# First stage joined to the attention block, z stores from the accumulators, sooner loads, and low halves on GpSimd

### What is the reference?

```python
def project_in(x, g_norm, w_in, pos):
    h = rmsnorm(x, g_norm)
    z = h @ w_in                      # (rows, 1024) @ (1024, 6656)
    qa, ka, va, qb, kb, vb, gb, gate_a, gate_b = jnp.split(z, _IN_CUTS, axis=-1)
    ...

def attend(q, k, v, bias, valid=None):
    s = jnp.einsum('bqhd,bkhd->bhqk', q, k).astype(F32) * (HEAD_DIM_A ** -0.5) + bias[None]
    ...
    p = jax.nn.softmax(s, axis=-1)
    return jnp.einsum('bhqk,bkhd->bqhd', p.astype(v.dtype), v)

att = band_attention_prompt(qa, ka, va, rel_bias[i])     # own chunk + 8 before, chunks of 64
ret, s_new = retention_prompt(qb, kb, vb, log_g)         # state carried from chunk to chunk
xp = xp + merge_out(att, ret, gb, ga, gbt, ...)
xp = channel_and_ple(xp, ...)                            # hierarchical MoE and embedding
```

### Which lines change?

1. `stage_a` becomes part of the block of attention; what it shares with attention is in a new class `FirstStage`. Attention's engines wait for the single stores and evictions they need. The semaphores of the first stage are given back in attention's tenth step.
2. In the first stage, the second tile's square, mean and normed halves come before the loop, its spread product after the second projection of tile 0; the second tile's loads are issued between the weight loads, and the bias loads are spread over four tiles.
3. Finished z panels of three of the four forms are written into the accumulators U and W and stored from there, with a semaphore for each pair of tiles; only form T1 uses the two staging buffers.
4. In prompt attention GpSimd forms the low halves of the hosted weights and the first three differences T2, T4 and T3; VectorE did both.
5. Retention's q and k rows of tile t + 2 are loaded before tile t's slots, its v rows after them as before; the first two cache keys of the sample attention are loaded inside retention's last slots, where the stores of the states are issued one slot sooner.

```diff
@@ -275,17 +275,25 @@
             at += n
         self.first = first + [at]
         self.slot_of = [next(n for n in range(len(SLOTS)) if i < self.first[n + 1]) for i in range(at)]
-        self.outs, self.stores, self.keeper, self.before = [], {}, {}, {}
-        total, last = 0, {}
+        self.outs, self.stores, self.keeper, self.before, self.settled = [], {}, {}, {}, {}
+        total, last, count, spare = 0, {}, [0] * (PAIRS + 2), 0
         for u, (g, f, j) in enumerate(PRODUCTS):
             total += 2 if f == 4 and j < PAIRS else 1
             self.outs.append(total)
             self.before[u] = last.get(j)
             last[j] = u
-            if (f in (1, 4, 5, 6) and j < PAIRS) or (j == PAIRS and f in (1, 6)):
-                self.stores[u] = len(self.stores)
+            stores = (f in (1, 4, 5, 6) and j < PAIRS) or (j == PAIRS and f in (1, 6))
+            if stores:
+                lane = j if j < PAIRS and f != 4 else PAIRS + spare % 2
+                spare += lane >= PAIRS
+                self.settled[u] = lane, count[lane]
+                count[lane] += 1
+                self.stores[u] = lane, count[lane]
                 n = {1: 0, 5: 0, 4: 1, 6: 1}[f]
                 self.keeper[2 * j + (f in (4, 5)) if j < PAIRS else NT - 1, 2 * g + n] = self.stores[u]
+            elif f in (0, 3) and j < PAIRS:
+                self.settled[u] = j, count[j]
+        self.all_stored = [(sem, 16 * n) for sem, n in zip(self.z_stored, count)]
         self.form_first = {}
         for u, (g, f, j) in enumerate(PRODUCTS):
...
@@ -350,11 +358,12 @@
 
     def store(self, sp, u):
         g, f, j = PRODUCTS[u]
-        n = self.stores[u]
+        lane, _ = self.stores[u]
         t = NT - 1 if j == PAIRS else 2 * j + (f in (4, 5))
         p = 2 * g + (f in (4, 6))
         sp.wait_ge(self.z_out, self.outs[u] if f != 4 else self.outs[u] - 1)
-        sp.dma_start(self.c.z[t, :, p * BANK:(p + 1) * BANK], self.zs[:, n % 2]).then_inc(self.z_stored[n % 2], 16)
+        src = self.zs[:, lane - PAIRS] if lane >= PAIRS else self.U[:, j] if f == 6 else self.W[:, j]
+        sp.dma_start(self.c.z[t, :, p * BANK:(p + 1) * BANK], src).then_inc(self.z_stored[lane], 16)
 
...
-    def split_lo(self, dve, q, piece):
+    def split_lo(self, eng, q, piece, op=None, taken_over=False):
         g, f = divmod(q, len(FORMS))
         name = FORMS[f]
         n = self.buffer[g][name]
-        dve.wait_ge(self.hi_ready, 4 * q + piece + 1)
-        dve.wait_ge(self.mixed, 4 * g + {"11": 1, "21": 3, "T2": 3, "T3": 4, "T1": 2, "T4": 3, "22": 4}[name])
-        self.c.nc.vector.tensor_tensor(self.raw_x[n][:, piece], self.raw[n][:, piece], self.high_f[q % 2][:, piece], ALU.subtract).then_inc(
+        eng.wait_ge(self.hi_ready, 4 * q + piece + 1)
+        if taken_over:
+            eng.wait_ge(self.lo_ready, 4 * q + piece)
+        eng.wait_ge(self.mixed, 4 * g + {"11": 1, "21": 3, "T2": 3, "T3": 4, "T1": 2, "T4": 3, "22": 4}[name])
+        (op or self.c.nc.vector.tensor_tensor)(self.raw_x[n][:, piece], self.raw[n][:, piece], self.high_f[q % 2][:, piece], ALU.subtract).then_inc(
             self.lo_ready, 1)
 
     def splits_hi(self, act, slot):
         for q, piece in self.pieces.get(slot, []):
             self.split_hi(act, q, piece)
 
-    def splits_lo(self, dve, slot):
+    def splits_lo(self, eng, slot, op=None):
         for q, piece in self.pieces.get(slot, []):
-            self.split_lo(dve, q, piece)
+            self.split_lo(eng, q, piece, op, (q, piece) in (self.pieces[0][0], self.pieces[SLOT_R][0]))
 
...
     def evict(self, dve, u):
 
@@ -413,12 +424,14 @@
         dve.wait_ge(self.unit_done, u + 1)
         if self.before[u] is not None:
             dve.wait_ge(self.z_out, self.outs[self.before[u]])
+        if u in self.settled:
+            lane, n = self.settled[u]
+            if n:
+                dve.wait_ge(self.z_stored[lane], 16 * n)
+        U, W = (self.V, None) if sample else (self.U[:, j], self.W[:, j])
         if u in self.stores:
-            n = self.stores[u]
-            if n >= 2:
-                dve.wait_ge(self.z_stored[n % 2], 16 * (n // 2))
-            z = self.zs[:, n % 2]
-        U, W = (self.V, None) if sample else (self.U[:, j], self.W[:, j])
+            lane = self.stores[u][0]
+            z = self.zs[:, lane - PAIRS] if lane >= PAIRS else U if f == 6 else W
         if f == 0:
             V.tensor_copy(U, bank).then_inc(self.z_out, 1)
         elif f == 1:
...
+class FirstStage:
+
+
+    def __init__(self, c):
+        self.c = c
+        s = self.stage = Stage(c.nc, "a")
+        c.stages.append(s)
+        self.hx_stored, self.k_stored, self.qT_stored, self.v_stored = s.dmas("hx_stored", "k_stored", "qT_stored", "v_stored")
+        self.ssq_ready, self.q_out, self.k_out, self.v_out, self.qT_done, self.qT_out, self.kT_out = s.counters(
+            "ssq_ready", "q_out", "k_out", "v_out", "qT_done", "qT_out", "kT_out")
+        self.sum_lo_stored = [c.sem(f"a_sum_lo_stored{n}") for n in range(4)]
+        self.sum_hi_stored = [c.sem(f"a_sum_hi_stored{n}") for n in range(2)]
+
+    def sums_stored(self, sp):
+        for m in range(4):
+            sp.wait_ge(self.sum_lo_stored[m], 16 * 4)
+        for m in range(2):
+            sp.wait_ge(self.sum_hi_stored[m], 16 * 8)
+
+    def stored(self, sp):
+        for stored in (self.hx_stored, self.k_stored, self.v_stored, self.qT_stored):
+            sp.wait_ge(*stored(NT - 1, 0))
+            sp.wait_ge(*stored(NT - 2, 1))
+        sp.wait_ge(self.c.consts_in, 32)
...
+        for n in range(3):
+            load_weights(n)
+        load_x(1)
+        load_weights(3)
+        load_xT(1)
+        for n in range(4, 6):
+            load_weights(n)
+        sp.dma_start(table, c.i["rel_reversed"]).then_inc(table_in, 16)
...
+            if t == 2:
+                sp.wait_ge(skew_stored, 16)
+            if 2 <= t < 6:
+                for n in (2 * t - 4, 2 * t - 3):
+                    sp.dma_start(c.bias[n:P:8], bass.AP(tensor=c.skew.tensor, offset=P - 1 - n, ap=[
+                        [SKEW - 8, DEC_S], [DEC_S * SKEW, HA], [1, NKB * P]])).then_inc(bias_in, 16)
...
+        square(0)
+        weights_hi(0)
+        hi(0)
+        for n in range(1, 6):
+            if n == 4:
+                square(1)
+            weights_hi(n)
+        hi(1)
...
+        for t in range(NT):
+            if t and t + 1 < NT:
+                square(t + 1)
+            act.wait_ge(*proj_done(t, 1))
+            act.wait_ge(*qT_done(t - 1))
+            nc.scalar.activation(q, ps[:, 2, :], ACT.Copy).then_inc(*q_out.inc)
...
+        for n in range(1, 6):
+            weights_lo(n)
+            if n == 4:
+                mean_square(1)
+                diagonal(1)
+        normalized(1)
+        lo(1)
+        for t in range(NT):
+            if t and t + 1 < NT:
+                mean_square(t + 1)
+                diagonal(t + 1)
+                normalized(t + 1)
+                lo(t + 1)
...
+        for t in range(NT):
+            project(t, 0)
+            if t and t + 1 < NT:
+                spread_root(t + 1)
+            project(t, 1)
+            if t == 0:
+                spread_root(1)
+            project(t, 2)
...
@@ -948,14 +990,20 @@
 
         def load_q(t):
             sp.wait_ge(*s_done(t - 2))
+            if t < 2:
+                sp.wait_ge(*A.qT_stored(t, t % 2))
             sp.dma_start(qT[:, t % 2].rearrange("p f n -> p (f n)"), row(c.qT, t)).then_inc(*q_in.inc(t % 2))
 
+        A.sums_stored(sp)
         load_q(0)
         load_q(1)
+        A.stored(sp)
         for r, (t, f) in enumerate(pairs):
             if r and f == 0 and t + 1 < PT:
                 load_q(t + 1)
             for n in (2 * r, 2 * r + 1):
+                if n == 8:
+                    sp.wait_ge(*A.qT_done(NT - 1))
                 if 8 <= n < 16:
                     sp.dma_start(c.bias_e[(n - 8) * DEC_S:(n - 7) * DEC_S, :], bass.AP(
                         tensor=c.skew.tensor, offset=(n - 8) * DEC_S * SKEW + (NKB * P - 1) - PAST, ap=[[SKEW - 1, DEC_S], [1, PAST + DEC_S]])).then_inc(
@@ -966,13 +1014,23 @@
                     sp.dma_start(c.y[(NE + n - 16) * P:(NE + n - 15) * P, :], zeros).then_inc(c.y_zeroed, 16)
             H.sync(sp, r)
             if r == len(pairs) - 2:
-                c.retention.load_rows(sp, 0)
+                c.retention.load_qk(sp, 0)
+                c.retention.load_v(sp, 0)
 
     @block.gpsimd
     def _(pool):
+        pool.wait_ge(*A.ssq_ready(NT - 1))
+        pool.wait_ge(c.bias_ready, 2)
         nc.gpsimd.memset(zeros, 0.0).then_inc(zeroed, 1)
-        give_back(c, *past)
+        for name in ("T2", "T4", "T3"):
+            H.mix(pool, nc.gpsimd.tensor_tensor, 0, name)
         for r in range(len(pairs)):
+            if r == 10:
+                pool.wait_ge(c.y_zeroed, 16)
+                for passed in (s_done, max_ready, p_ready):
+                    pool.wait_ge(*passed(1, 1))
```

(221 more changed lines are left out.)

318 lines of the change are left out of this document (61 added, 257 removed).

### Where does the old version spend its time?

The page is one execution under the profiler, slowest core; times in us unless marked ns, Lnnn a source line. Parts: engine busy times, 40 slices in busy tenths (PEclk is TensorE's granted clock), DMA queues, the critical chain, the costliest instruction groups (busy, mean ns, idle before and its releaser), DMA issues. The chain is left out here.

```text
span 2014.2 us, 26565 instructions
## 1 busy us (share of the span) xinstructions
PE 1833.9 (91%) x9302; PEld 1491.1 (74%) x9302; DVE 1348.5 (67%) x1733; ACT 839.1 (42%) x1051; POOL 294.6 (15%) x248
## 2 busy tenths in 40 slices
PE   5997899998978888879999998899999999999698
PEld 4876677766766776657788887678888888888486
DVE  5342676677667568545644633689888989888684
ACT  4221233433310010023422212477778787777442
POOL 1120011011033124000222100200000000000220
PEclk9999899999989898989999998899999999999899
DMA  8767578745756766589433634789999999998862
GB/s 264 229 249 256 195 267 281 249 158 170 254 168 213 259 246 204 191 301 362 180 123 115 222 115 160 297 330 397 390 403 395 403 397 403 398 397 328 292 202 80
DMA packets 142689, 530.91 MB, mean 264 GB/s; under 512 B 20608, under 2 KB 32008, under 8 KB 128008
## 3 DMA queue, kind: packets, MB, share of 16 engines
q1 hardware_dynamic: 132816, 503.66, 68.4%
q0 software_dynamic: 7200, 18.88, 2.7%
q10 hardware_dynamic: 2584, 7.21, 1.0%
HBM read 431.78 MB, written 105.25 MB: 267 GB/s over the span
## 5 line engine op out<-in xcount | busy, mean ns | idle before, releaser
L161 PE MATMUL psum<-host_w_rounded,host_x_rounded 128*128 128x512 f32 x640 | 270.3, 422 | 70.7 <-DVE arena L437 18.9
L2762 DVE TENSOR_TENSOR expert_w_rounded<-arena,expert_w_rounded 128x2048 fp32r<-128x2048 f32 x126 | 283.2, 2289 | 36.6 <-ACT expert_w_rounded L2697 34.6
L162 PE MATMUL psum<-host_w_rounded,host_x_rounded 128*128 128x512 f32 x640 | 257.8, 403 | 0.0
L163 PE MATMUL psum<-host_w_rounded,host_x_rounded 128*128 128x512 f32 x640 | 257.7, 403 | 0.0
L162 PE MATMUL psum<-expert_w_rounded,expert_x_rounded 128*128 128x512 f32 x640 | 250.2, 391 | 0.0
L2697 ACT ACTIVATE expert_w_rounded<-arena 128x2048 fp32r<-128x2048 f32 x126 | 233.9, 1911 | 0.5 <-ACT arena L2416 0.5
L161 PEld LDWEIGHTS psum<-host_w_rounded,host_x_rounded 128*128 128x128 f32 x640 | 125.8, 197 | 109.7 <-issue 78.6
L161 PE MATMUL psum<-expert_w_rounded,expert_x_rounded 128*128 128x512 f32 x504 | 202.1, 401 | 0.0
L163 PE MATMUL psum<-expert_w_rounded,expert_x_rounded 128*128 128x512 f32 x504 | 197.1, 391 | 0.0
L389 ACT ACTIVATE host_w_rounded<-arena 128x512 fp32r<-128x512 f32 x140 | 78.5, 619 | 280.0 <-PE psum L163 274.9
L163 PEld LDWEIGHTS psum<-host_w_rounded,host_x_rounded 128*128 128x128 f32 x640 | 125.1, 196 | 28.1
(11 more groups left out here) (309 smaller groups left out, 3629.6 us busy)
## 6 DMA issues: line engine op xcount, KB each, us to landing
arena<-w_gate_e SPq DMA_DIRECT2D x32, 2048.0 KB, 15.1
arena<-w_up_e SPq DMA_DIRECT2D x32, 2048.0 KB, 15.6
arena<-w_down_e SPq DMA_DIRECT2D x32, 2048.0 KB, 14.1
host_x_rounded<-hx_scratch SPq DMA_DIRECT2D x80, 512.0 KB, 4.7
host_x_rounded<-sx_scratch SPq DMA_DIRECT2D x80, 512.0 KB, 4.3
arena<-w_in SPq DMA_DIRECT2D x26, 1024.0 KB, 8.4
y_scratch<-arena SPq DMA_DIRECT2D x49, 512.0 KB, 12.2
z_scratch<-arena SPq DMA_DIRECT2D x90, 256.0 KB, 4.7
```

The source lines that it names most:

```text
L161: nc.tensor.matmul(out, x_hi, w_hi, start=first, stop=False)
L162: nc.tensor.matmul(out, x_hi, w_lo, start=False, stop=False)
L163: return nc.tensor.matmul(out, x_lo, w_hi, start=False, stop=last)
L2762: nc.vector.tensor_tensor(c.exact(raw), raw, c.high(his[0 if last_down(n, e) else n][:, half, :]), ALU.subtract).then_inc(*w_lo_ready[n].inc)
```

### How fast was the old version?

| | |
|---|---|
| median of 3 runs | 2015.12 us (2012.57 to 2020.1) |
| the profiled execution's own time | 2016.02 us |
| its span in the profile | 2014.2 us |
| mean granted TensorE clock | 0.962 of full speed |
| PE busy | 1833.9 us (91%) |
| DVE busy | 1348.5 us (67%) |
| ACT busy | 839.1 us (42%) |
| POOL busy | 294.6 us (15%) |
| DMA | 530.91 MB, 264 GB/s on average |

### What did the forecast say?

The prediction took TensorE to bound the kernel where the change acts, so its waits could be won: 7 + 8 + 10 + 15 - 2 is 38 us, giving 1977 us, 8 times in 10 between 1960 and 1999.

### Did it help?

Change in run time: -2.6%.

The kernel after takes 1960.45 us (median of 4 runs, 1957.92 to 1964.35) against 2013.84 us: the ratio of the means is 0.9741, with a 95% interval from 0.9697 to 0.9785. The profiled execution took 1961.13 us with a span of 1959.3 us.

What follows compares the result with a forecast made beforehand.

Steps and rivals of the forecast that it cites:

- First tile: First stage: TensorE's 7.21 us wait before the second tile's diagonal product goes and the clock returns sooner; 7 us.
- Block boundary: Into attention: of the 13.9 us wait for its q load, still queued behind the hosted weights, 8 us go.
- Cache keys: Sample attention: of the 12.2 us wait for cache keys, asked for two slots earlier, 10 us go.
- Evictions and low halves: Retention and attention: about 15 us of TensorE's waits for evictions end; GpSimd's low halves and first differences cost 2 us.
- The way to slower: Attention: GpSimd delays low halves, each of 17 form changes costs TensorE 3 us, 51 us more; 2028 us; slower: 0.04.

### Why was the prediction right, and where its terms were not?

The forecast, faster by 38 us, was right in direction, and the time fell into its range of 1960 to 1999 us by 0.45 us. That is luck in part: three terms of 25 us in sum came to about 5 us, the fourth (13 us) to 24.3 us, and 24.5 us came in retention, mostly from a part of the change that had no term. The main cause of the measured outcome is that VectorE, which works in order, no longer held TensorE up in attention and retention. In attention 23.1 us went, because finished panels are stored from the accumulators and because GpSimd forms the low halves; with both put back 22.4 us returned. VectorE's waits for z stores there fell from 31.4 to 2.2 us. In retention 24.5 us went, mostly because its q and k rows are loaded sooner, ahead of a tile's slots; with these loads put back 20.9 us returned.

- **First tile, 7 us predicted, 1.6 us came.** The prediction took TensorE's wait of 7.21 us before the second tile's diagonal product as saved. The wait did end (0.51 us), but that was the step that failed: the chain to the third tile did not come sooner. TensorE was ready for the third tile at 44.2 us instead of 52.0 us, while VectorE formed that tile's diagonal at 52.8 us instead of 50.2 us, so TensorE got a new wait of 8.91 us. A part of it comes from the same move: it let the bias table's spread to memory go out at 35.52 us instead of 28.78 us, beside the stores of the sums, and ScalarE waited 8.62 us for one of these before the third tile's square. With the spread issued sooner, TensorE's wait was 5.59 us and the first stage ended at 183.9 instead of 189.4 us.
- **Block boundary, 8 us predicted, 3.8 us came.** The reason was right, the size was not: TensorE waits 10.1 us for the q load behind the hosted weights, where it waited 13.9 us.
- **Cache keys, 10 us predicted, nothing came.** TensorE's wait of 12.2 us for the keys became waits of 4.9 and 7.3 us, 12.2 us again, and with the keys loaded as before the kernel took 1959.29 us against 1960.45 us. What failed was to price a load by its own wait alone. The next instructions of VectorE wait for the q rows and for the stores of four states; the trace before shows VectorE in the same place waiting 13.1 us for the q rows. With the q rows loaded sooner VectorE still waited 11.4 us, for those stores. Whether storing the states sooner would end it was not tried.
- **Evictions and low halves, 15 - 2 = 13 us predicted; attention gave 23.1 us and the 18 us behind it 1.2 us.** The mechanism was right, but the term was too small and looked in the wrong stretch. It was sized by TensorE's rows with an eviction as releaser, the two largest of them in retention. Those two took 21.9 us before and still take 16.5 us. In attention the rows of this kind fell from 13.0 to 1.7 us, and TensorE's idle time from 21.2 to 4.2 us. With the staging buffers back attention grew by 13.1 us, with the low halves back on VectorE by 17.2 us, with both by 22.4 us. From the state with both put back, one part alone saves 5.2 or 9.3 us and the two 22.4 us. The reading that fits is that VectorE works in order: while either delay stays, it still holds the evictions that TensorE needs. The price of a low half on VectorE, 967 ns, was the mean of all 140 in the kernel; the 68 of attention took 864 ns each, 55.8 us in place of 66 us.
- **Sooner q and k loads in retention, no term; they are most of 24.5 us.** This part of the change was passed over: the prediction put a price on the keys alone. VectorE's waits in the trace before named it, 15.3 us for the load of z rows. With these loads put back retention took 255.1 us in place of 234.2 us, and the kernel 1982.05 us. Some 3.6 us of retention's 24.5 us are not assigned; retention differs by 4.1 us between the kernels that leave its loads alone, the one with the staging buffers back among them (237.5 us), so no gain of the sooner stores is shown there.
- **The clock was counted only in the first stage.** TensorE's busy time fell by 15.8 us (1833.9 to 1818.1) for the same 9302 matmuls, 29% of the 54.9 us, as the mean granted clock rose from 0.962 to 0.969. The traces show TensorE at the lower of its two levels, 1.2 and not 2.4 GHz, after a long wait, and its idle time fell by 39.1 us: after the 7.21 us wait of the kernel before, its matmuls of 128x512 took 0.63 us until 36 us and 0.39 us from then on, and the ten microseconds from 30 us show a mean clock of 0.68. With retention's loads put back its matmuls took 7.9 us more, at a clock of 0.91 against 0.94. The Trainium skill, page "TensorE: Matmul & The Clock Gate", section "Part 1: The HAM clock gate", says that an idle array drops to the lower clock; the trace agrees, by the 0.68 behind that wait.
- **The way to slower, GpSimd holding the low halves back, 2028 us:** it did not come. A low half took GpSimd 1337 ns, not the 1.16 us worked out from a quarter of a difference, but TensorE shows no wait for one in attention.

### What carries over to other kernels?

When TensorE is paced by an engine that works in order, read that engine's own list of waits beside the rows of TensorE that name it: it names the store or the load behind them, here one of 15.3 us that TensorE's rows did not show. It is no price: with the staging buffers back VectorE waited 45.2 us for stores, and attention grew by 13.1 us. Two causes that delay the same engine hide each other, so each put back alone does not tell its share; put both back too. A wait that ends is saved only if the next instruction of the same chain has what it needs; before counting it, look up what else the chain's engines wait for in that place, and what the move pushes into a busy stretch of memory traffic.

### What did the runs show of the hardware?

A GpSimd instruction that reads two tiles of SBUF held some VectorE instructions until it had ended. VectorE (DVE) in the kernel after, at the way into attention, four low halves in one row, and GpSimd (POOL) beside it:

```profile
193.47 11.14 DVE L408 TENSOR_TENSOR host_w_rounded<-arena,host_w_rounded 128x512 fp32r<-128x512 f32 x4
```

```profile
194.42 9.64 POOL L379 TENSOR_TENSOR arena<-arena 128x2048 f32<-128x2048 f32 x2 [33.57 <-DMA arena<-w_in]
```

The same four took 2.50 us in the kernel before, with GpSimd idle. Here the first two took 1.29 us together; the third and the fourth took 4.98 and 5.03 us, and each ended about 0.5 us after one of GpSimd's two differences. VectorE's scaling of the softmax weights (128x512, one tile of SBUF in and one out) grew from 488 to 1249 ns on average over attention; its copies from PSUM (689 and 688 ns) and its maxima (820 and 820 ns for 128x640) did not change. The Trainium skill, page "SBUF — State Buffer", section "Who interferes with whom", has this as one port pair that the two engines take in turn for a whole instruction: a VectorE instruction with two SBUF inputs, or in a two-port mode, blocks against GpSimd's reads, a reduction or one with at most one SBUF input outside these modes does not. The trace agrees on which of these instructions grew and which did not; the mode of the scaling is not recorded. It did not decide this change: with the low halves on VectorE the kernel was 23 us slower all the same.

One small transfer slowed its neighbours far beyond its bytes. The spread of the bias table, 384 KB from 8 partitions, moved at about 49 GB/s with the transfer engines mostly 40 to 50% busy; beside it the 256 KB stores of the sums took 6.7 us to land (median of the four issued before 48 us), against 2.4 us (of eight) in the kernel that issued the spread at 30.28 us in place of 35.52 us. Why it is so slow was not tested.
